# A third of the next projection inside the end of each prompt attention (hybrid decoder step, one core)

### What is the reference?

```python
hn = rms_norm(x, g_n)
fox_qkv, fox_f, nsa_q, nsa_kv, nsa_g, pool_u, mem_q, z = split_projection(
    jnp.einsum('btd,de->bte', hn, w_in))
o_a = fox_prompt(fox_qkv[:, :, 0], fox_qkv[:, :, 1], fox_qkv[:, :, 2], lf)
o_b = nsa_prompt(nsa_q, nsa_kv, nsa_g, pe, w1, w2)
o_c = pool_mix(pool_u, jnp.arange(T), T, p_w, p_s)
o_m = mem_attention(mem_q, mem_kv)
y = mix_out(x, [o_a, o_b, o_c, o_m], z, w_o)
...
```

### Which lines change?

The first third of the tile that follows each attention (tile 9, 13, 21) moves into the attention. `attend` gets the tile's number as `beside`. In the round behind the last scores TensorE issues the steps k = 0 to 2 of the third (9 matmuls) ahead of the values of the last unit but one, in the next round k = 3 to 5 ahead of the values of the last unit, and behind these k = 6 and 7. `chunk` gets a range of steps for this; its waits (split weights, banks free) come with k = 0. So that bank 3 is free, the parity in `score_bank` is flipped for all units but the first four of NSA. The wait for s_on leaves the end of `attend` and stands now ahead of the gates (attention 1) and of the transposes of tiles 2 and 20 (attentions 2 and 3). The list of steps starts with the second third of each of these tiles; behind attention 1 this brings third 28 ahead of the gates.

```diff
@@ -139,11 +139,11 @@
          ("attend", 0),
-         ("chunk", 27), ("gates", 0), ("pair", 6), ("chunk", 28), ("chunk", 29), ("take", 9),
+         ("chunk", 28), ("gates", 0), ("pair", 6), ("chunk", 29), ("take", 9),
...
-         ("project", 13), ("natural", 2), ("natural", 5), ("take", 13), ("gather", 0),
+         ("chunk", 40), ("chunk", 41), ("natural", 2), ("natural", 5), ("take", 13), ("gather", 0),
...
-         ("project", 21), ("natural", 20), ("take", 21), ("pool_mean", 0),
+         ("chunk", 64), ("chunk", 65), ("natural", 20), ("take", 21), ("pool_mean", 0),
@@ -178,7 +178,7 @@
-    return 2 * e + (u % 2 if UNITS[u][4] <= 4 else 0)
+    return 2 * e + ((u + (u not in range(NSA_0, NSA_0 + 4))) % 2 if UNITS[u][4] <= 4 else 0)
@@ -626,14 +626,14 @@
-            def chunk(m, c):
+            def chunk(m, c, ks=range(KC)):
 
                 s = m % 2
-                if c == 0:
+                if c == 0 and ks[0] == 0:
                     pe.wait_ge(s_split, m + 1)
                     taken(m - 2)
                 t = slice(c * CH, (c + 1) * CH)
-                for k in range(KC):
+                for k in ks:
                     last = passes(bk(3 * s + c)[:, 0:CH], (WH[:, s, k, :], WL[:, s, k, :]), (hh[:, k, t], hl[:, k, t]), k)
@@ -762,7 +762,7 @@
-            def attend(u0, u1):
+            def attend(u0, u1, beside):
@@ -776,11 +776,13 @@
                 for u in range(u0 + 2, u1 + 2):
                     if u < u1:
                         scores(u)
+                    else:
+                        chunk(beside, 0, range(0, 3) if u == u1 else range(3, 6))
                     weigh_v(u - 2)
                     if u - 1 < u1:
                         turn_p(u - 1)
-
-                pe.wait_ge(s_on, u1)
+                chunk(beside, 0, range(6, KC))
+
                 pe.wait_ge(s_cA, even(G0[u1]))
                 pe.wait_ge(s_cD, odd(G0[u1]))
@@ -1116,6 +1118,8 @@
                 elif step == "natural":
+                    if n in (2, 20):
+                        pe.wait_ge(s_on, PHASE[1 if n == 2 else 2][1])
                     natural(n)
@@ -1125,7 +1129,7 @@
                 elif step == "attend":
-                    attend(*PHASE[n])
+                    attend(*PHASE[n], (9, 13, 21)[n])
@@ -1133,6 +1137,7 @@
                 elif step == "gates":
+                    pe.wait_ge(s_on, PHASE[0][1])
                     gates()
```

### Where does the old version spend its time?

How to read it: one execution, slowest core, us unless ns; L and a number is a source line. 1 busy time by engine, 2 the same in 40 slices (tenths; PEclk the granted TensorE clock), 3 DMA queues, 4 the chain that set the end, 5 groups by cost and what they waited for, 6 DMA issues and landing times.

```text
span 801.0 us, 15145 instructions
## 1 busy us (share of the span) xinstructions
PE 748.0 (93%) x5664; PEld 634.2 (79%) x5664; DVE 362.8 (45%) x756; ACT 274.9 (34%) x630; POOL 183.0 (23%) x197
## 2 busy tenths in 40 slices
PE   1899998998998999999989999899999999999996
PEld 1899866996778998999867776699887779777773
DVE  4742364425781301313366776359531136523334
ACT  6522364223671303211156677311122226211201
POOL 4146650252120421220231223325311110000000
PEclk9999999999998999998999999899999999999999
DMA  8424200343304455221500000013335677455521
GB/s 266 154 58 118 57 27 18 80 149 109 155 2 129 152 151 169 58 76 31 171 3 3 2 2 2 1 38 87 93 116 152 177 217 227 143 184 184 169 83 56
DMA packets 101879, 81.51 MB, mean 102 GB/s; under 512 B 10013, under 2 KB 95276, under 8 KB 101736
## 3 DMA queue, kind: packets, MB, share of 16 engines
q1 hardware_dynamic: 100352, 79.74, 32.8%
q10 hardware_dynamic: 1456, 0.82, 0.4%
HBM read 70.91 MB, written 13.87 MB: 106 GB/s over the span
## 4 chain that ended last, share of the span: by engine, by line
PE 83%; ACT 5%; DVE 4%; issue 3%; DMA 2%; SPq 2%; POOL 1%; POOLq 0%; ACTq 0%; DVEq 0%
PE PS L596 17%; PE PS L598 16%; PE PS L597 16%; PE PS L758 6%; PE PS L714 5%; PE PS L821 4%; PE PS L735 4%; PE PS L1042 2%; ACT PP L1295 2%; SPq L2343 2%; PE PS L795 1%; DMA OB<-in_x_prompt 1%; DMA PP<-in_cache_mem_kv 1%; PE PS L762 1%; DVE PP L1572 1%
## 5 line engine op out<-in xcount | busy, mean ns | idle before, releaser
L596 PE MATMUL PS<-HH,WH 128*128 128x344 f32 (+1 forms) x752 | 260.4, 346 | 6.4 <-issue 1.8
L598 PE MATMUL PS<-HH,WL 128*128 128x344 f32 (+1 forms) x752 | 254.2, 338 | 0.0
L597 PE MATMUL PS<-HL,WH 128*128 128x344 f32 (+1 forms) x752 | 254.2, 338 | 0.0
L596 PEld LDWEIGHTS PS<-HH,WH 128*128 128x128 f32 x752 | 145.3, 193 | 19.4 <-issue 7.0
L597 PEld LDWEIGHTS PS<-HL,WH 128*128 128x128 f32 x752 | 145.4, 193 | 5.9 <-issue 0.5
L598 PEld LDWEIGHTS PS<-HH,WL 128*128 128x128 f32 x752 | 145.3, 193 | 5.7
L2048 POOL TENSOR_TENSOR WH<-WR,onesc 128x1024 fp32r<-128x1024 f32 x31 | 61.0, 1967 | 341.8 <-PE PS L598 208.7
L1295 ACT ACTIVATE PP<-PP,stat 128x640 f32<-128x640 f32 (+7 forms) x96 | 70.9, 744 | 25.0 <-DVE stat L1572 25.0
L2050 POOL TENSOR_TENSOR WL<-WR,WH 128x1024 fp32r<-128x1024 f32 x31 | 76.6, 2472 | 2.4
L714 PE MATMUL PS<-AUG 64*128 64x512 f32 (+3 forms) x288 | 56.9, 499 | 4.6 <-DVE stat L1572 2.5
L1188 ACT ACTIVATE AUG<-PS 128x512 f32<-128x512 f32 (+4 forms) x80 | 44.5, 557 | 34.8 <-PE PS L735 34.7
(11 more groups left out here) (347 smaller groups left out, 929.5 us busy)
## 6 DMA issues: line engine op xcount, KB each, us to landing
WR<-in_w_in SPq DMA_DIRECT2D x26, 512.0 KB, 4.8
PP<-in_nsa_w SPq DMA_DIRECT2D x16, 512.0 KB, 4.3
OB<-in_x_prompt SPq DMA_DIRECT2D x8, 512.0 KB, 6.6
out<-NAT SPq DMA_DIRECT2D x2, 2048.0 KB, 7.7
PP<-in_cache_fox_kv SPq DMA_DIRECT2D x32, 128.0 KB, 2.2
WR<-in_x_prompt SPq DMA_DIRECT2D x8, 512.0 KB, 4.2
out<-PP SPq DMA_DIRECT2D x8, 512.0 KB, 2.9
out<-in_state_nsa_win SPq DMA_DIRECT2D x1, 4088.0 KB
```

The costliest lines, as they stand in the source:

```text
L596: mm(out, lhs[0], rhs[0], start=(k == 0), stop=False)
L597: mm(out, lhs[0], rhs[1], start=False, stop=False)
L598: return mm(out, lhs[1], rhs[0], start=False, stop=(k == KC - 1))
```

### What were the times without the change?

| | |
|---|---|
| median of 3 runs | 802.08 us (800.58 to 804.32) |
| the profiled execution | 802.73 us |
| its span, first to last instruction | 801.0 us |
| mean granted clock of TensorE | 0.981 |
| TensorE busy (PE) | 748.0 us, 93% |
| TensorE weight loads (PEld) | 634.2 us, 79% |
| VectorE (DVE) | 362.8 us, 45% |
| ScalarE (ACT) | 274.9 us, 34% |
| GpSimd (POOL) | 183.0 us, 23% |

### Did it help?

Change in run time: -1.6%.

The changed kernel takes 788.29 us (median of 6 runs, 786.55 to 793.66); the kernel before takes 802.87 us beside it (6 runs, 800.02 to 804.32). The ratio is 0.984, with a 95% interval of 0.981 to 0.987: 14.6 us faster, where 11.2 us less than 802.08 was forecast, 790.9. A second set of 6 runs on another occasion gave 789.22 us (788.38 to 790.18), ratio 0.985 (0.981 to 0.988).

A forecast was written before the change was run, and what follows sets the result against it. TensorE's own queue (93% busy), with stops and half clock at the attention exits, was taken as the bound. 13.9 - 1.1 (new stop) - 1.6 (clock) = 11.2 us off 802.08 gave 790.9 us, range 787.5 to 796.5.

The forecast's parts named there:

- the three exits: Ends of attentions 1, 2, 3: stops filled and clock kept up, gaining 4.2, 4.8 and 5.0 us, together 13.9.
- the tails that stood for the seams: At the exits, row tails of about 0.15 us each allowed for shape changes costing 0 to 0.1 us.
- The stop at pair job 6: Behind attention 1, TensorE would newly wait 1.1 us (0 to 1.4) for SP's later fourth load.
- The clock behind the gates: Gates plus the new stop before pair job 6 would more often than not halve the clock, costing 1.6 us.
- the rival's 789.3: No clock fall behind the gates after attention 1, so the gain is 12.8 us; chance 0.2.
- the sum for a profiled execution: Whole kernel: the profiled 802.73 us less the forecast gain of 11.2 us, giving 791.5 us.
- the clock falls anyway: Clock still falls at the attention exits, so only the stops go: 6.2 us gained, 795.9 us; chance 0.15.
- The rule on transposes: At the exits, transposes don't count as busy like matmuls, so the clock could still fall; no separate size.
- The gain passes through: Behind the exits all follows TensorE's order, so the full gain reaches the end; contrary rival 798 to 802, chance 0.07.
- the exit is what counts, slower than before: Later last units set the pace behind every attention: 4.7 us slower, 806.8 us; chance 0.03.
- The anchor: Whole kernel before the change: median 802.08 us, against which 790.9 was forecast.

The follow-up runs named there:

- the filler: Throwaway 344-column matmuls in the stops ahead of the last two units' values, against the changed kernel with each whole third behind its attention; 791.99 us, ratio 0.988.
- the gates four times: Changed kernel, but the 18 matmuls of the gates are issued four times; 796.01 us, one run.
- the pair job later: Changed kernel, but pair job 6 stands behind the last third of tile 9; 789.24 us (4 runs) and 786.62 us (6 runs).
- the third in one piece: Changed kernel, but all 24 matmuls of the third stand ahead of the values of the last unit but one; 793.53 us, ratio 0.990.

### Why was the prediction right, point by point?

- *What bounds it, and the three exits.* Right: 4.32, 4.72 and 4.92 us measured for 4.2, 4.8 and 5.0. Laying the new order out piece by piece with the rows' own ends was good to 0.1 us an exit; the tails that stood for the seams did so fairly.
- *The stop at pair job 6.* Right in kind and size, 1.12 and 1.20 us for 1.1. It came from following each queue that the moved step passes: SP's eight loads behind s_on. The last unit of attention 1 ended at 132.19 + 0.36 = 132.55, 1.1 us later than before.
- *The clock behind the gates.* The weakest step. I put -1.6 us in the sum as if each execution had it. One trace of two has it, and by the two medians (788.3 and 789.2) the kernel lies at the rival's 789.3, where it is left out, rather than at 790.9. Its size is right: from pair job 6 to the next transposes it is 8.69 us in the first trace and 10.26 in the second, 1.6 us more. Over all kernels it came in three of four traces with the stop ahead of pair job 6 (not in the changed kernel's first), and in one of five without it (the filler); the gates four times had it inside the gates. So the stop is not needed for it, and that it makes it likelier is suggested by nine traces, not shown; how often an execution has it is open, since a run's mean clock doesn't tell the place.
- *How near 790.9 came.* Partly luck. The second trace has the fall, and still took 790.18 us where the sum for a profiled execution gives 791.5, although it also has a stop of 1.29 us at 77 us that the trace of before lacks. What it has less than that trace is again the sample part's stretch at half clock and a part of the one behind the 64 matmuls, about 3 us, which no term of the sum foresaw.
- *The rival "the clock falls anyway".* Not the case as a whole, at no exit of the changed kernel's two traces, but seen in two of the seven traces with the third inside attention 3, in the place that it named: with the pair job later (6.90 us for 5.50) and with the third in one piece. The rule on transposes that was weighed with it (the Trainium skill, TensorE: Matmul & The Clock Gate, Part 4: PE-mode transpose) would have the exits less busy than they look; the exits hold 1.00 with their transposes between the pieces, which neither needs the rule nor refutes it, since every one has full-width matmuls on both sides.
- *The gain passes through.* Right: behind the exits the waits of TensorE in the changed kernel name nothing new but the load. The rival in which the exit is what counts, slower than before, is out: the last units do end later, and only pair job 6 feels it.
- *The anchor.* 802.08 was the median of three; with more runs it is 801.7 to 802.9. The two profiled executions differ by 16.2 us, and 3 of it are stretches at half clock elsewhere: a single trace pair overstates this change.

### What carries over to other kernels?

A few stops of half a microsecond in front of dense matmuls can cost more than their length, since the clock can fall with them; fill them with part of what comes next, in as many pieces as there are stops, rather than in one. If there is nothing to fill them with, work that is thrown away is still a gain to try. When a step becomes faster, look at which loads had been hidden behind its slowness, and move their consumer by one step.

### What did the runs show of the hardware?

TensorE's clock fell to half while it was busy without a break, in 72 matmuls of 48x128 weights and 16 moving columns: 3.00 of 3.00 us busy at 0.72 and then 0.50. The Trainium skill, TensorE: Matmul & The Clock Gate, Part 1, describes the clock as following how busy TensorE has been; by this trace the busy share that a profile shows is not that measure. The second thing not expected is the size of the spread in one kernel on one core: 11 us between executions of the kernel before, which follow the time at half clock with a correlation of 0.95.
